# Building the transposed inverse on TensorE instead of by VectorE transposes, in a delta-rule mixer

## The edit

The transposes of VectorE (`turn_blocks_dve`) and the signal `own_done` go. At levels 1 to 4 `level_b_pe` issues four more 64 x 64 matmuls, with the operands swapped, which give the other copy's correction in columns 128:256 of bank 7, and one VectorE subtraction of 256 columns updates both copies. The first turned copy comes from `start_pe`, four 64 x 64 matmuls of the first blocks with the identity into bank 6, and from a subtraction from the identity (`start_turned_dve`), after the second half of a weight split. `start_pe` stands behind `second_values_pe` (for head 0: ahead of `head_unit_pe(u, 0, 6, 8)`) and takes over the wait for `e_last`. GpSimd's blocks of level 2 wait for `inv` instead of `own_done`.

```diff
@@ blocks_pool
             if b == 2:
-                G.wait_ge(own_done, (LEVELS - 2) * hd + 1)
+                G.wait_ge(inv, LEVELS * hd + 1)
...
-        def turn_blocks_dve(src, dst):
-
-            return V.transpose(xt[:, dst:dst + 2, :].rearrange("p a n -> p (a n)"), xt[:, src:src + 2, :].rearrange("p a n -> p (a n)"))
-
-        def begin_inverse_dve(hd):
+        def start_pe(hd):
+            T.wait_ge(first_blocks, hd + 1)
+            T.wait_ge(e_last, hd + 1)
+            for t in range(NT):
+                for s, rows in enumerate(HALF_ROWS):
+                    mm = T.matmul(bank[6][rows, t * HB:(t + 1) * HB], low_b[rows, 0, t, s * HB:(s + 1) * HB],
+                                  ident[rows, s * HB:(s + 1) * HB], start=True, stop=True)
+            mm.then_inc(start_mm, 1)
+
+        def start_own_dve(hd):
             V.wait_ge(first_blocks, hd + 1)
-            need(V, zx_mm, 6 * hd)
             for s, rows in enumerate(HALF_ROWS):
-                ins = V.tensor_tensor(xt[rows, 2:4, :], eye[rows, :].unsqueeze(1).to_broadcast([HB, NT, HB]),
-                                      low_b[rows, 0, :, s * HB:(s + 1) * HB], ALU.subtract)
-            ins.then_inc(own_done, 1)
-            V.wait_ge(own_done, (LEVELS - 2) * hd + 1)
-            turn_blocks_dve(2, 0).then_inc(inv, 1)
+                V.tensor_tensor(xt[rows, 2:4, :], eye[rows, :].unsqueeze(1).to_broadcast([HB, NT, HB]),
+                                low_b[rows, 0, :, s * HB:(s + 1) * HB], ALU.subtract)
+
+        def start_turned_dve(hd):
+            V.wait_ge(start_mm, hd + 1)
+            V.tensor_tensor(xt[:, 0:2, :], eye[:].unsqueeze(1).to_broadcast([P, NT, HB]), two(bank[6][:, 0:P]),
+                            ALU.subtract).then_inc(inv, 1)
@@ level_a_pe
             T.wait_ge(inv, LEVELS * hd + b)
-            if b == 1:
-                T.wait_ge(e_last, hd + 1)
@@ level_b_pe
             T.wait_ge(z_done, 6 * hd + b)
-            T.wait_ge(own_done, (LEVELS - 2) * hd + b)
...
             for t in range(NT):
                 for rows in HALF_ROWS:
-                    mm = T.matmul(bank[7][rows, t * HB:(t + 1) * HB], xt[rows, 2 + t, :], z[rows, t * HB:(t + 1) * HB],
+                    T.matmul(bank[7][rows, t * HB:(t + 1) * HB], xt[rows, 2 + t, :], z[rows, t * HB:(t + 1) * HB],
+                             start=True, stop=True)
+            for t in range(NT):
+                for rows in HALF_ROWS if b < LEVELS - 2 else HALF_ROWS[:1]:
+                    mm = T.matmul(bank[7][rows, (2 + t) * HB:(3 + t) * HB], z[rows, t * HB:(t + 1) * HB], xt[rows, 2 + t, :],
                                   start=True, stop=True)
-            if b == LEVELS - 2:
-                for t in range(NT):
-                    mm = T.matmul(bank[7][HALF_ROWS[0], (2 + t) * HB:(3 + t) * HB], z[HALF_ROWS[0], t * HB:(t + 1) * HB],
-                                  xt[HALF_ROWS[0], 2 + t, :], start=True, stop=True)
             mm.then_inc(zx_mm, 1)
@@ level_b_dve
             if b < LEVELS - 2:
-                V.tensor_tensor(xt[:, 0:2, :], xt[:, 0:2, :], two(bank[7][:, 0:P]), ALU.subtract).then_inc(inv, 1)
-                V.wait_ge(inv, LEVELS * hd + b + 1)
-                turn_blocks_dve(0, 2).then_inc(own_done, 1)
+                V.tensor_tensor(xt[:, 0:4, :], xt[:, 0:4, :], bank[7][:, 0:4 * HB].rearrange("p (a n) -> p a n", n=HB),
+                                ALU.subtract).then_inc(inv, 1)
                 return
@@ delta_pe (twice) and gate_a_pe: after second_values_pe(hd - 1)
+                start_pe(hd)
@@ delta_dve and gate_a_dve
-            begin_inverse_dve(hd)
+            start_own_dve(hd)
             lo_half(1)
+            start_turned_dve(hd)
             key_sides_dve(hd)
```

More of the change, by code:

```diff
@@ L1390, in program @@
         (ss_mm, scales_done, scales_kept, k_flipped, v_flipped, row_g, dec_in, lo_exp, up_exp, up_dec_done, e_last,
-         qk_mm, low_done, first_blocks, blocks_done, own_done, inv, z_mm, z_done, zx_mm,
+         qk_mm, low_done, first_blocks, blocks_done, start_mm, inv, z_mm, z_done, zx_mm,
          vbeta_done, att_done, kb_done, kdec_done, qexp_done) = signals(
             "ss_mm scales_done scales_kept k_flipped v_flipped row_g dec_in lo_exp up_exp up_dec_done e_last "
-            "qk_mm low_done first_blocks blocks_done own_done inv z_mm z_done zx_mm "
+            "qk_mm low_done first_blocks blocks_done start_mm inv z_mm z_done zx_mm "
             "vbeta_done att_done kb_done kdec_done qexp_done")
```

## The program it belongs to

```python
CHUNK = 64
A_HEADS = 8
A_DK = 128
A_DV = 256
...
def chunk_gated_delta_rule(q, k, v, beta, g):
    ...
    lower = jnp.where(strict, jnp.einsum('bhncd,bhnmd->bhncm', k_beta, k) * decay, 0.0)
    eye = jnp.broadcast_to(jnp.eye(CHUNK, dtype=jnp.float32), lower.shape)
    t_inv = lax.linalg.triangular_solve(lower, eye, left_side=True, lower=True, unit_diagonal=True)
    u = jnp.einsum('bhncm,bhnme->bhnce', t_inv, v * beta[..., None])
    w = jnp.einsum('bhncm,bhnmd->bhncd', t_inv, k_beta * jnp.exp(g_cum)[..., None])
    ...
```

## Baseline

| | |
|---|---|
| median of 3 runs | 1386.31 us (1386.04 to 1387.6) |
| the profiled execution's own time | 1386.04 us |
| its span in the trace | 1384.6 us |
| mean granted TensorE clock | 0.99 |
| TensorE busy | 1333.1 us, 96% |
| TensorE weight loads busy | 1197.2 us, 86% |
| VectorE busy | 924.2 us, 67% |
| ScalarE busy | 713.9 us, 52% |
| GpSimd busy | 93.5 us, 7% |
| chain that ended last | TensorE 88%, VectorE 7%, ScalarE 3%, issue 1% |

### Profiler output for the unedited kernel

How to read it: one execution, slowest core, us unless ns; L and a number is a source line. 1 busy time by engine, 2 the same in 40 slices (tenths; PEclk the granted TensorE clock), 3 DMA queues, 4 the chain that set the end, 5 groups by cost and what they waited for, 6 DMA issues and landing times.

```text
span 1384.6 us, 23595 instructions
## 1 busy us (share of the span) xinstructions
PE 1333.1 (96%) x9692; PEld 1197.2 (86%) x9692; DVE 924.2 (67%) x1495; ACT 713.9 (52%) x1207; POOL 93.5 (7%) x178
## 2 busy tenths in 40 slices
PE   6999999999899999998999999999999999899996
PEld 5887999998769999988999988878998887789895
DVE  5775797777767977767776677755565654655552
ACT  5555665555566655557455555554333443444441
POOL 1000000000000000011222232200000000000000
PEclk9999999999999999999999999999999999899998
DMA  7434465553333655542333322355543544455530
GB/s 271 179 131 159 141 219 188 183 183 126 135 136 124 213 192 195 190 168 92 123 122 123 122 93 103 112 183 213 191 153 137 180 176 154 170 197 196 182 122 31
DMA packets 33771, 218.35 MB, mean 158 GB/s; under 512 B 4352, under 2 KB 5888, under 8 KB 8192
## 3 DMA queue, kind: packets, MB, share of 16 engines
q1 hardware_dynamic: 29488, 210.78, 42.2%
q10 hardware_dynamic: 4176, 6.06, 1.3%
HBM read 215.78 MB, written 1.05 MB: 157 GB/s over the span
## 4 chain that ended last, share of the span: by engine, by line
PE 88%; DVE 7%; ACT 3%; issue 1%; DMA 0%; POOL 0%; ACTq 0%; DVEq 0%; POOLq 0%
PE bank L310 26%; PE bank L312 25%; PE bank L311 25%; PE bank L1612 1%; DVE sb_w_lo L274 1%; PE bank L1629 1%; DVE sb_w_lo L272 1%; PE bank L733 1%; PE bank L422 1%; DVE sb_w_lo L291 1%; PE bank L1473 1%; PE bank L754 1%; ACT sb_w_hi L264 1%; PE bank L682 1%; DVE sb_h_lo L458 0%
## 5 line engine op out<-in xcount | busy, mean ns | idle before, releaser
L310 PE MATMUL bank<-sb_h_hi,sb_w_hi 128*128 128x256 f32 x1536 | 446.1, 290 | 12.4 <-DVE sb_w_lo L303 7.7
L311 PE MATMUL bank<-sb_h_lo,sb_w_hi 128*128 128x256 f32 x1536 | 432.7, 282 | 0.0
L312 PE MATMUL bank<-sb_h_hi,sb_w_lo 128*128 128x256 f32 x1536 | 432.2, 281 | 0.0
L310 PEld LDWEIGHTS bank<-sb_h_hi,sb_w_hi 128*128 128x128 f32 x1536 | 292.7, 191 | 21.4 <-issue 10.0
L272 DVE TENSOR_TENSOR sb_w_lo<-sb_raw,sb_w_hi 128x1024 fp32r<-128x1024 f32 x182 | 222.0, 1220 | 123.5 <-ACT sb_w_hi L264 123.1
L311 PEld LDWEIGHTS bank<-sb_h_lo,sb_w_hi 128*128 128x128 f32 x1536 | 292.8, 191 | 2.8 <-issue 1.4
L312 PEld LDWEIGHTS bank<-sb_h_hi,sb_w_lo 128*128 128x128 f32 x1536 | 292.4, 190 | 0.0
L264 ACT CAST sb_w_hi<-sb_raw 128x1024 fp32r<-128x1024 f32 x188 | 197.3, 1049 | 85.6 <-PE bank L312 85.6
L274 DVE TENSOR_TENSOR sb_w_lo<-sb_raw,sb_w_hi 128x1024 fp32r<-128x1024 f32 x182 | 222.2, 1221 | 0.0
L265 ACT CAST sb_w_hi<-sb_raw 128x1024 fp32r<-128x1024 f32 x188 | 197.6, 1051 | 0.0
L310 PE MATMUL bank<-sb_w_hi,sb_h_hi 128*128 128x256 f32 (+1 forms) x480 | 154.0, 321 | 3.1 <-DVE sb_h_lo L456 1.4
(11 more groups left out here) (355 smaller groups left out, 1953.2 us busy)
## 6 DMA issues: line engine op xcount, KB each, us to landing
sb_raw<-stream SPq DMA_DIRECT2D x199, 1024.0 KB, 4.8
sb_row<-rows ACTq DMA_DIRECT2D x3, 512.0 KB, 4.5
sb_x<-x SPq DMA_DIRECT2D x2, 512.0 KB, 5.5
sb_raw<-stream SPq DMA_DIRECT2D x2, 512.0 KB, 7.2
sb_norm_b<-norm_b ACTq DMA_DIRECT2D x4, 256.0 KB, 3.3
out<-sb_x ACTq DMA_DIRECT2D x4, 256.0 KB, 2.0
sb_retain<-retain ACTq DMA_DIRECT2D x1, 768.0 KB, 4.1
sb_masks<-mask_full ACTq DMA_DIRECT2D x1, 192.0 KB, 2.4
```

The source lines that it names most:

```text
L310: T.matmul(out_ap, l_hi, r_hi, start=start, stop=False, **kw)
L311: T.matmul(out_ap, l_hi, r_lo, start=False, stop=False, **kw)
L312: return T.matmul(out_ap, l_lo, r_hi, start=False, stop=stop, **kw)
```

## A guess before measuring

TensorE was taken to set the delta rule's pace, busy 31.88 of 32.00 us. Added level groups 9.0, start groups 3.2 and gaps 1 sum to 13 us over 1386.3: 1399.0 us predicted, range 1395.0 to 1402.0.

## Timing with the edit

The edit cost 0.8% of the run time.

The changed kernel takes 1396.44 us (median of 4 runs, 1395.84 to 1397.3) against 1386.17 us of the kernel before (median of 4 runs, 1385.78 to 1387.6): ratio 1.008, 95% interval 1.0066 to 1.0092. It is 10.3 us slower. Eight more executions of the changed kernel (the profiled one among them) are not in this median; they took 1396.84 to 1399.02 us (median 1397.66), so the typical loss may be nearer 11 us.

What follows compares the result with a forecast made beforehand.

Steps and rivals of the forecast that it cites:

- The strongest way to the other side: Added matmuls fall into TensorE's gaps, freed VectorE time removes half the idle time before `xt`'s users: about 1381 us; faster 0.04.
- VectorE's gain is slack: Delta rule: VectorE loses 40 transposes, 12.4 us, partly given back to wider and new subtractions; the loss is mostly slack.
- GpSimd's later blocks of level 2: In the delta rule, GpSimd's level 2 comes later but has microseconds of room.
- 0.28 us for an added group: Levels 1 to 4 of 8 heads: four more matmuls cost 0.28 us in each of 32 groups, 9.0 us.
- 0.45 us for a start group in seven heads: Start group of each head but head 0: its own change of shape costs about 0.45 us, 3.2 us in all.
- the group would be free in head 0: Head 0's start group: the new wait for GpSimd's first blocks moves existing TensorE idle time forward, adding about nothing.
- the gaps of the later heads grow by 1 us: At the wider subtraction, TensorE's short gaps in the later heads grow by an estimated 1 us in all.
- head 0 pays for its four levels: Head 0's levels 1 to 4 were charged 0.28 us per added group, like all 32 groups.

## Afterwards

### Why the prediction was right, and which of its terms were off

The forecast was 1399.0 us, 13 us slower, from TensorE paying nearly full price for work taken from VectorE. It came out 10.3 us slower, at 1396.44 us (ratio 1.008, interval 1.0066 to 1.0092). The mechanism was right and the size 2.6 us too large; in head 0 the outcome rested on the clock, which the forecast had not looked at.

**The main cause is TensorE's issue time for the added small matmuls.** TensorE was full in the delta rule (31.88 us of 32.00 busy before, and the same after). The change adds a group of four 64 x 64 matmuls at each of levels 1 to 4 of eight heads, 32 groups, and a start group of four in each head, which makes the head's first turned copy. With the added groups of levels 1 to 4 left out, so that the second copy of the inverse is no longer right, and everything else of the change kept, the kernel took 1389.59 us, 6.9 us less than the changed kernel. With the start group as the only change it took 1389.7 us, 3.4 us more than before. In the traces the eight heads grew by 10.0 us, 1.35 to 1.49 us in each but the first. Up to the start of head 7 the changed kernel is 8.53 us longer than before, and the two parts made alone are 6.20 us (levels) and 2.30 us (start) longer.

The strongest way to the other side had been that the added matmuls fall into gaps and the freed VectorE time removes idle time. It did not happen: TensorE's time from group to group grew by the full 0.23 us at 25 of the 28 level products of heads 1 to 7. At the other three the matmuls did fall into a wait, as told below.

**Step "VectorE's gain is slack": right.** 40 transposes of 0.311 us went, 12.4 us; the 32 subtractions of the levels grew from 0.286 to 0.422 us and eight of 0.288 us came, 6.7 us. VectorE's busy time fell by 6.3 us and the kernel got slower. VectorE waited more for TensorE instead: 22.7 us ahead of the levels' subtractions, where it had been 14.8 us. GpSimd's later blocks of level 2 had the room that was forecast: TensorE never waited for them.

**Step "0.28 us for an added group": mis-sized, 0.23 us.** The figure had been read from the first start of eight records to the start of the next small group. What an addition costs is the difference of two whole groups, from their first start to the next projection: 0.61 - 0.38 = 0.23 us. The change of shape at the end is paid once, with or without the added four. In the heads 1 to 7 the forecast had 28 x 0.28 = 7.8 us; at 0.23 us it would be 6.4 us, and it came to 25 x 0.23 = 5.8 us, as three groups cost nothing (below).

The Trainium skill, on its page "TensorE: Matmul & The Clock Gate", section "Part 3: Packing small matmuls — row/col tiling", says that small matmuls in different row groups of the array overlap. This case's trace goes with it loosely: eight records in two halves of the rows cost 0.23 us, and so do the four records of level 5 that lie in one half (0.61 us from 676.93 to 677.54, less 0.38 us). But putting the added ones half by half instead of in turns made a group only 0.05 us dearer, so how much of the cheapness is overlap stays open.

**Step "0.45 us for a start group in seven heads": slightly small.** With the start as the only change, heads 1 to 7 grew by 0.48 to 0.62 us, 3.8 us together, where 3.2 us had been forecast. The start group stands between two runs of larger matmuls, so here a change of shape is paid on both sides: 0.90 us from the start of the state product ahead of it to the next projection (729.51 to 730.41), where the state product alone had 0.24 us. Of the 0.66 us between them, 0.08 us comes back right behind, as the first projection then takes 0.23 us to its follower instead of 0.31 us; the rest of what the heads' totals do not show was not traced. That the group would be free in head 0 came true: TensorE stood still there for 2.31 us ahead of it, as it had for 2.28 us before.

**Step "the gaps of the later heads grow by 1 us": too large, 0.4 us.** It happens at one place, between level 1 and level 2 of heads 4 to 6. There VectorE is in a weight split, the subtraction starts 1.0 us behind the level's first matmul with or without the added four, and TensorE waits for it. From that matmul to level 2 it was 1.44 us before and 1.57 us after: the subtraction's growth, 0.13 us in each of three heads. In return the three added groups cost nothing there, since they fill the wait. With the added matmuls left out and the wider subtraction kept the time was 1.58 us, which shows both. That is why heads 4 to 6 grew less (0.80 to 0.85 us with only the levels changed) than heads 1 to 3 (0.93 us).

**Step "head 0 pays for its four levels": missed.** The forecast let the start group be free in head 0 but charged 4 x 0.28 us for its levels, 1.1 us. Head 0 took 35.53 us against 35.51 us. What pays for the added work is a stretch at the lower granted clock, which the forecast had not looked at. Before, TensorE idled 2.28 us, did one small group, idled another 0.70 us, and then ran at half clock, 1.2 GHz, for 2.7 us. After, the idle time is cut: 2.31 us, then 2.06 us of work, then 0.45 us, and the clock stays at 2.4 GHz. The first matmuls behind each idle time, of before and then of after:

```profile
655.92 0.45 PE L1612 MATMUL bank<-sb_d_xt,sb_d_low_b 64*64 64x64 f32 x8 [2.28 <-POOL sb_d_low_b L1587]
657.07 0.55 PE L310 MATMUL bank<-sb_h_hi,sb_w_hi 128*128 128x256 f32 x1 [0.70 <-DVE sb_w_lo L291]
```

```profile
655.61 0.45 PE L1596 MATMUL bank<-sb_ident,sb_d_low_b 64*64 64x64 f32 x8 [2.31 <-DVE sb_d_low_b L1578]
658.12 0.45 PE L1616 MATMUL bank<-sb_d_xt,sb_d_low_b 64*64 64x64 f32 x8 [0.45 <-DVE sb_d_xt L1608]
```

The same 3 us by the windows of before and then of after:

```profile
657.00:660.00 3.00, 2.93 (x14) 2.96 (x15) 3.00 (x4) 0.41 (x2) 3.00 (x3) 0.52 0.66 213
```

```profile
657.00:660.00 3.00, 2.55 (x27) 2.31 (x25) 3.00 (x6) 1.01 (x3) 2.73 (x3) 1.00 0.36 74
```

In the kernel before, twelve projection matmuls at the half clock started 0.213 us apart, where 0.117 us is usual, which is 1.15 us; with the 0.70 us of its second wait, less the new 0.45 us, that is 1.40 us, and the added work is 4 x 0.23 us and about 0.5 us for the start group, 1.4 us too. With the start group as the only change, head 0 was 0.90 us shorter than before. With that group moved behind the projections in head 0, so that 2.1 us of idle time stood in one piece ahead of the level, the clock was 0.50 for the next 5 us and head 0 took 38.03 us in the one execution, of which some 1.2 us may be chance: with only the levels changed head 0 took 36.47 us in one trace and 37.65 us in another. The saved clock is in part luck, though. Four kernels have the start group ahead of the projections. Three of them kept the full clock in their traces: the changed kernel, the one with the start as the only change, and the one with the added matmuls in another order. In the fourth, without the added level matmuls, the clock fell to half at 657.5 us, during the work between the two idle times, and head 0 took 35.71 us. In all four traces with the other orders (before, twice with only the levels changed, and with the start group moved behind the projections) it fell. So the order favours the full clock and does not ensure it.

**What the median hides.** Added up, the forecast had 7.8 us for the levels of heads 1 to 7, 1 us for the gaps, 3.2 us for the start groups and 1.1 us for the levels of head 0, 13 us; the traces show 5.8, 0.4, 3.8 and 0, which is 10.0 us. The 10.3 us also rest on medians that hold the clock of stretches where nothing was changed: between two executions of the kernel with only the levels changed, on two chips, the delta rule began 2.69 us apart, at 0.97 and 0.91 of the clock in the first 60 us. That kernel's medians, 1396.64 and 1396.99 us, lie over the changed kernel's 1396.44 us though its traced heads are shorter, and eight further executions of the changed kernel took 1396.84 to 1399.02 us. So the measured loss is firm to about 1 us, and the account of it by stretches is firmer than that.

### What to carry to other kernels

Where one engine is full and another has slack, moving even a cheap repair step (here a 0.31 us transpose) to the full engine costs its issue time there, except where that engine waits anyway; count it as the difference of two groups, from first start to the next foreign instruction, and charge an isolated small group for a change of shape on each side. Before forecasting a stretch that idles, read its granted clock: here work that split a long idle time went with the full clock in three traces of four and about paid for itself in the changed kernel, and the same work placed twelve matmuls later went with 2.5 us more, in one execution. When two medians differ by a few microseconds, compare stretch by stretch between two fixed instructions, since the clock of an untouched stretch can move the total by as much.

### What was not expected of the hardware

- VectorE's transpose of a 128 x 128 float32 tile takes 0.311 us, about as long as a subtraction of 128 columns that reads PSUM (0.286 us). The Trainium skill, on its page "VectorE: DVE Perf Modes", section "The three transpose paths", gives 311 ns for bf16 and says that it turns 32 x 32 blocks only; this trace shows the same time for float32.
- Four more 64 x 64 float32 matmuls of the shape just issued cost 0.23 us, while the same number as a group by itself between larger matmuls costs about 0.54 us (3.8 us over seven heads).
- The granted clock fell to half in head 0 after two idle times of 2.28 and 0.70 us with one small group between, and after 0.9 and 2.1 us; after 2.31 and 0.45 us with 2.06 us of work between it held in three traces (idle times within 0.02 us of these), and in a fourth it fell during that work.
- GpSimd's multiplication by the triangle mask (256 columns) took 1.72 us before in every head, and 0.73 us in the median after, when it started later and beside other VectorE work. What it shared with VectorE was not tried.
